# Input halves before squares, two tiles side by side, and 32x32 joins in a hybrid encoder block

### Which function is being tuned?

```python
n = rms_norm(h, g_mix)
proj = n @ w_in                      # b_a, c_a, x_a, qkv, z, beta/alpha, gates
y_a = c_a * dwconv_centred(b_a * x_a, conv_a)
qkv = silu(dwconv_centred(qkv, conv_qkv))          # 4 heads of 128
# both directions, chunks of 64:
kb, vb = k * beta, v * beta
a = where(strict, (kb @ k.T) * decay, 0)
t_inv = triangular_solve(eye + a, eye)             # the inverse that is built here
u, w = t_inv @ vb, t_inv @ (kb * exp(g))
# scan over the 8 chunks with state S, then
o = rms_norm(o, g_dn_norm) * silu(z)
h = h + (sigmoid(g_a) * (y_a @ w_a_out) + sigmoid(g_dn) * (o @ w_dn_out)) @ w_o
h = h + square(relu(rms_norm(h, g_ffn) @ w_ff1)) @ w_ff2
h = h + sigmoid(rms_norm(h, g_ple) @ w_ple_gate) * (p @ w_ple_proj)
out = rms_norm(h, g_final)
```

### What does the change do?

Five things are changed.

- The squares leave the first stage. `two_parts(j)` makes only the halves of two input blocks, `square(j)` comes later, and VectorE adds the squares instead of GpSimd. The scaling of the small weights goes ahead of the first halves.
- The first weight slab is fetched and split by halves of the depth (`first_split`), for tiles 0 and 1 at once, and the two tiles take turns, two units each. The small products and the norm follow them; the second slab is fetched ahead of the large masks.
- In tiles 6 and 7 the turn of the value tile two back (`tokens`) stands after five units, not after two, and the fill ahead of the inverse has 14 units for 12.
- The root for the key lengths (`key_roots`, on ScalarE) stands before the matrices are made.
- Each `join` is made of products of 32x32 tiles straight from `xt_c`, two or four for a set, where it was one 64x64 product for each half of a set from the widened `tri_x`. X^T is widened only after the last join.

```diff
     ahead = [("split", i + 1)] if 0 < i < KV_TILES - 1 and i != H + 1 else []
     early = [("tokens", i - 2)] if i >= H + 2 else []
     late = [("tokens", i - 1)] if 2 < i <= H else []
-    return [*units[:2], *ahead, *early, *units[2:7], *late, *units[7:], ("kv_norm", i), ("kv_conv", i)]
-START_FILL, INVERSE_FILL, MAPS_FILL, SCAN_FILL = 12, (2, 1), 1, 2
+    return [*units[:2], *ahead, *units[2:5], *early, *units[5:7], *late, *units[7:], ("kv_norm", i), ("kv_conv", i)]
+START_FILL, INVERSE_FILL, MAPS_FILL, SCAN_FILL = 14, (2, 1), 1, 2
 OWN_MAPS = NB
 MAPS_AT = {0: 0, OWN_MAPS: 1, 1: 2, 2: 3, 3: 4}
 def make_schedule():
-    s = [("squares", 0), ("split", 0), ("squares", 1), ("squares", 2), ("squares", 3), ("split", 1)]
-    beside = {1: {1: [("sums",)], 5: [("norm",), ("kv_norm", 0), ("kv_conv", 0), ("own_norm",)], 7: [("small", 0), ("small", 1)]},
-              2: {k: [("small", k + 2)] for k in range(KD - 2)},
-              3: {1: [("make_ident32",)], 3: [("tokens", 0)], 5: [("tokens", 1)], 7: [("spread", 0), ("spread", 1), ("gate_sums",)]},
+    s = [("two_parts", 0), ("square", 0), ("first_split", 0, 0), ("first_split", 1, 0), ("two_parts", 1),
+         ("first_split", 0, 1), ("first_split", 1, 1), ("two_parts", 2), ("two_parts", 3), *(("square", j) for j in range(1, 4))]
+    for k in range(0, KD, 2):
+        s += [("kv", i, k + n) for i in range(2) for n in range(2)]
+        if k == KD - 2:
+            s[-2:-2] = [("sums",)]
+    s += [("small", 0), ("small", 1), ("norm",), ("split", 2), *(("small", k) for k in range(2, KD)),
+          ("kv_norm", 0), ("gates_in",), ("kv_norm", 1), ("kv_conv", 0), ("kv_conv", 1), ("own_norm",)]
+    beside = {3: {1: [("make_ident32",)], 3: [("tokens", 0)], 5: [("tokens", 1)], 7: [("spread", 0), ("spread", 1), ("gate_sums",)]},
               4: {1: [("decay", 0), ("decay", 1)]}}
-    for i in range(H):
+    for i in range(2, H):
         steps = project(i)
-        if i == 0:
-            del steps[-2:]
         if i == 2:
-            steps[-2:] = [("gates_in",), ("kv_norm", i), ("kv_conv", i), ("log_decays",)]
+            steps.append(("log_decays",))
         for st in steps:
             s.append(st)
             if st[:2] == ("kv", i):
...
     upto(("tokens", H - 1))
     s += [("kk", 0), ("kk", 1)]
     upto(("kv", H, KD - 1))
-    s += [("key_factors",), ("make_k", 0), ("make_k", 1)]
+    s += [("key_factors",), ("key_roots",), ("make_k", 0), ("make_k", 1)]
     upto(("kv_norm", H))
-    s += [("split", H + 2), ("seed",), ("level", 1), ("first_inverse",), ("key_lengths",)]
+    s += [("split", H + 2), ("seed",), ("level", 1), ("key_lengths",)]
     fill(START_FILL)
     for l in range(1, GROW):
         for what in ("grow", "join"):
...
             sp.dma_start(cols[:], cols_in).then_inc(cols_in_s, 16)
             (first, second), (from_first, from_second) = (
-                [t.rearrange("p (k n) -> p k n", k=KD)[:, :, i * P:(i + 1) * P] for i in range(2)]
-                for t in (slab(0), stream[0]))
+                [t[:, i * (SLAB // 2):(i + 1) * (SLAB // 2)] for i in range(2)] for t in (slab(0), stream[0]))
             for i in range(4):
                 sp.dma_start(xn[:, 2 * i:2 * i + 2, :], x_in[:, 2 * i:2 * i + 2, :]).then_inc(x_in_s[i], 16)
                 if i == 0:
                     sp.dma_start(first, from_first).then_inc(head_s, 16)
+                elif i == 1:
+                    sp.dma_start(second, from_second).then_inc(slab_s[SLOT[0]], 16)
             sp.dma_start(masks[:, 0:P], masks_in[:, 0:P]).then_inc(ident_s, 16)
-            sp.dma_start(second, from_second).then_inc(slab_s[SLOT[0]], 16)
+            load(1)
             sp.dma_start(masks[:, P:], masks_in[:, P:N_KEPT]).then_inc(masks_in_s, 16)
-            load(1)
             sp.dma_start(h_t[:], x_own).then_inc(own_in_s, 16)
             sp.dma_start(p_t[:], p_own).then_inc(p_in_s, 16)
             for s in LOADS[2:SLOTS_A]:
...
             def kv(i, k):
-                if k == 0:
+                if i < 2:
+                    if k % H == 0:
+                        pe.wait_ge(flo_s, 2 * (k // H) + i + 1)
+                    pe.wait_ge(nlo_s, k + 1)
+                elif k == 0:
                     wait_split(pe, i)
-                    if i >= 2:
-                        pe.wait_ge(kvn_s, i - 1)
-                if i == 0:
-                    pe.wait_ge(nlo_s, k + 1)
+                    pe.wait_ge(kvn_s, i - 1)
                 w = slice(k * P, (k + 1) * P)
                 first_k, last_k = k == 0, k == KD - 1
                 for a in range(2):
...
                         last = mm(compact_bank(at)[half(e), i, :], lhs(half(e), i), rhs(half(e), i), start=True, stop=True)
                 return last
+            def blocks(g, lhs, rhs, turn=0):
+                for i in range(g * GS, (g + 1) * GS):
+                    for t in range(4) if i < NB * H else (2, 3):
+                        last = mm(compact_bank(g)[quarter(t ^ turn), i - g * GS, :], lhs[quarter(t), i, :],
+                                  rhs[quarter(t), i, :], start=True, stop=True)
+                return last
             def sets_of(m, g):
                 return lambda rows, i: m[rows, g * GS + i, :]
...
             def join(g, l):
                 pe.wait_ge(gev_s[g], l)
-                pe.wait_ge(tri_s[g], l)
-                chunks(g, g, sets_of(tri_x, g), sets_of(g_c, g)).then_inc(join_s[g], 1)
+                if l > 1:
+                    pe.wait_ge(xt_s[g], l - 1)
+                blocks(g, xt_c, g_c).then_inc(join_s[g], 1)
             def cross(g):
                 pe.wait_ge(n_s, GROW)
...
             def cross2(g):
                 pe.wait_ge(gev_s[g], GROW)
                 pe.wait_ge(xt_s[g], GROW - 1)
-                for i in range(g * GS, (g + 1) * GS):
-                    for t in range(4) if i < NB * H else (2, 3):
-                        last = mm(compact_bank(g)[quarter(t ^ 1), i - g * GS, :], g_c[quarter(t), i, :],
-                                  xt_c[quarter(t), i, :], start=True, stop=True)
-                last.then_inc(gap_s[g], 1)
+                blocks(g, g_c, xt_c, turn=1).then_inc(gap_s[g], 1)
             def four(o, lhs, rhs, start=True, stop=True):
                 for h in range(H):
...
                 act.wait_ge(x_in_s[j], 16)
                 for k in (2 * j, 2 * j + 1):
                     A(n_hi[:, k, :], xn[:, k, :], ACT.Copy, scale=gain(k)).then_inc(nhi_s, 1)
+            def square(j):
+                for k in (2 * j, 2 * j + 1):
                     if k > SQ_BUFS:
                         act.wait_ge(ssq_s, k - SQ_BUFS)
                     A(sq_x[:, 0 if k == 0 else 1 + (k - 1) % SQ_BUFS, :], xn[:, k, :], ACT.Square).then_inc(sqx_s, 1)
+            def first_split(i, h):
+                if h == 0:
+                    act.wait_ge(head_s, 16)
+                else:
+                    wait_slab(act, 0)
+                A(by_depth(kv_hi, i)[:, depths(h)], kv_weights(i)[:, depths(h)], ACT.Copy).then_inc(fhi_s, 1)
             def norm():
                 act.wait_ge(var_s, 1)
...
             def join(g, l):
                 act.wait_ge(join_s[g], l)
                 A(of_group(x_c, g), compact_bank(g), ACT.Copy).then_inc(x_s[g], 1)
-                widen(g, l + 1)
-            def widen(g, l):
-                if l == 1:
-                    act.wait_ge(seed_s, 1)
-                else:
-                    act.wait_ge(xt_s[g], l - 1)
-                for h in range(2):
-                    last = A(of_group(tri_x, g)[:, :, quarter(h)], of_group(xt_c, g), ACT.Copy, scale=in_half[h])
-                last.then_inc(tri_s[g], 1)
-            def first_inverse():
-                for g in range(GROUPS):
-                    widen(g, 1)
+                if l == GROW - 1:
+                    act.wait_ge(xt_s[g], l)
+                    for h in range(2):
+                        last = A(of_group(tri_x, g)[:, :, quarter(h)], of_group(xt_c, g), ACT.Copy, scale=in_half[h])
+                    last.then_inc(tri_s[g], 1)
             def decayed_keys():
...
                 link(V.scalar_tensor_tensor(t, t, -0.5, x, ALU.mult, ALU.mult))
                 return V.scalar_tensor_tensor(to, t, 1.5, root, ALU.add, ALU.mult)
-            def squares(j):
+            def two_parts(j):
+                if j == 0:
+                    dve.wait_ge(cols_in_s, 16)
+                    w16 = cols[:, C_W16:C_W16 + KD * 16].rearrange("p (k n) -> p k n", k=KD)
+                    V.tensor_tensor(w16, w16, over(small_cols(C_GMIX, KD), 16), ALU.mult).then_inc(w16_s, 1)
                 for k in (2 * j, 2 * j + 1):
                     dve.wait_ge(nhi_s, k + 1)
                     V.scalar_tensor_tensor(n_lo[:, k, :], xn[:, k, :], gain(k), n_hi[:, k, :].bitcast(F32), ALU.mult,
                                            ALU.subtract).then_inc(nlo_s, 1)
+            def square(j):
+                for k in range(max(2 * j, 1), 2 * j + 2):
```

(67 more changed lines are left out.)

### What does the profiler show before the change?

The page is one execution under the profiler, slowest core; times in us unless marked ns, Lnnn a source line. Parts: engine busy times, 40 slices in busy tenths (PEclk is TensorE's granted clock), DMA queues, the critical chain, the costliest instruction groups (busy, mean ns, idle before and its releaser), DMA issues.

```text
span 329.5 us, 5783 instructions; the slowest of 8 cores (321.9 to 329.5 us)
## 1 busy us (share of the span) xinstructions
PE 279.6 (85%) x2482; PEld 174.4 (53%) x2482; DVE 124.3 (38%) x264; ACT 104.5 (32%) x226; POOL 20.4 (6%) x26
## 2 busy tenths in 40 slices
PE   0659999993699999899999999988899986877753
PEld 0649999793699856446575555643333322212212
DVE  1593548598646363144327333220210000000222
ACT  4650359944504421652321115310212100000141
POOL 1480003000000100000031000000000000000000
PEclk9985999998579999999979999999999999879996
DMA  7999021030030099967193899999999999999900
GB/s 173 299 350 331 39 74 60 0 129 0 2 129 2 15 327 305 346 289 258 68 306 140 263 303 334 341 346 344 349 342 352 334 341 330 330 352 333 348 14 32
DMA packets 13193, 74.40 MB, mean 226 GB/s; under 512 B 1264, under 2 KB 3952, under 8 KB 4720
## 3 DMA queue, kind: packets, MB, share of 16 engines
q1 hardware_dynamic: 13168, 74.03, 66.4%
HBM read 73.77 MB, written 0.26 MB: 225 GB/s over the span
## 4 chain that ended last, share of the span: by engine, by line
PE 55%; DMA 21%; DVE 13%; ACT 8%; issue 2%; SPq 1%; DVEq 0%; ACTq 0%
PE dense L990 21%; DMA ring_b<-stream 10%; DMA ring_c<-stream 8%; PE extra L787 7%; PE dense L719 4%; DMA xn<-x_in 3%; PE dense L720 3%; PE dense L721 3%; PE extra L845 3%; DVE n_lo L1342 3%; PE extra L889 2%; PE dense L1006 2%; PE extra L819 2%; PE extra L732 1%; PE extra L879 1%
## 5 line engine op out<-in xcount | busy, mean ns | idle before, releaser
L719 PE MATMUL dense<-n_hi,kv_hi 128*128 128x264 f32 x128 | 43.6, 341 | 15.0 <-DVE kv_lo L553 12.2
L720 PE MATMUL dense<-n_lo,kv_hi 128*128 128x264 f32 x128 | 39.6, 309 | 0.0
L721 PE MATMUL dense<-n_hi,kv_lo 128*128 128x264 f32 x128 | 39.6, 309 | 0.0
L719 PEld LDWEIGHTS dense<-n_hi,kv_hi 128*128 128x128 f32 x128 | 27.4, 214 | 17.4 <-DVE kv_lo L553 13.0
L990 PE MATMUL dense<-ring_b,k_t 128*64 128x512 f32 x88 | 26.5, 597 | 2.4 <-DMA ring_b<-stream 1.4
L720 PEld LDWEIGHTS dense<-n_lo,kv_hi 128*128 128x128 f32 x128 | 27.6, 215 | 0.3 <-issue 0.2
L721 PEld LDWEIGHTS dense<-n_hi,kv_lo 128*128 128x128 f32 x128 | 27.4, 214 | 0.0
L990 PE MATMUL dense<-ring_a,k_t 128*64 128x512 f32 x72 | 24.8, 594 | 0.6 <-issue 0.6
L990 PE MATMUL dense<-ring_b,k_tok 128*64 128x512 f32 x56 | 19.0, 597 | 4.9 <-DMA ring_b<-stream 4.9
L990 PE MATMUL dense<-ring_a,k_tok 128*64 128x512 f32 x48 | 20.6, 677 | 2.3 <-DMA ring_a<-stream 2.3
L990 PE MATMUL dense<-ring_a,n_own 128*64 128x512 f32 x72 | 20.2, 610 | 1.6 <-ACT conv_t L1256 1.6
(11 more groups left out here) (302 smaller groups left out, 455.4 us busy)
## 6 DMA issues: line engine op xcount, KB each, us to landing
ring_b<-stream SPq DMA_DIRECT2D x29, 1024.0 KB, 15.2
ring_a<-stream SPq DMA_DIRECT2D x28, 1024.0 KB, 14.5
ring_c<-stream SPq DMA_DIRECT2D x6, 1024.0 KB, 14.0
a_wide<-stream SPq DMA_DIRECT2D x3, 1024.0 KB, 17.7
xn<-x_in SPq DMA_DIRECT2D x4, 528.0 KB, 9.6
ring_a<-stream SPq DMA_DIRECT2D x2, 512.0 KB, 8.9
masks<-masks_in SPq DMA_DIRECT2D x1, 800.0 KB, 12.4
h_t<-x_own SPq DMA_DIRECT2D x1, 256.0 KB, 11.7
```

Source lines behind the costliest of these rows:

```text
L719: mm(o, kv_hi[:, i % 2, w], n_hi[:, k, t], start=first_k, stop=False)
L720: mm(o, kv_hi[:, i % 2, w], n_lo[:, k, t], start=False, stop=False)
L721: last = mm(o, kv_lo[:, i % 2, w], n_hi[:, k, t], start=False, stop=last_k)
```

### What were the times without the change?

| what | value |
|---|---|
| median of 3 runs | 329.96 us (328.89 to 331.4) |
| the profiled execution's own time | 331.32 us |
| its span on the slowest core | 329.5 us (all cores 321.9 to 329.5 us) |
| TensorE matmul busy | 279.6 us (85%) |
| VectorE busy | 124.3 us (38%) |
| ScalarE busy | 104.5 us (32%) |
| GpSimd busy | 20.4 us (6%) |
| DMA | 74.40 MB, mean 226 GB/s |
| TensorE in 0 to 10.9 us / 10.9 to 30 us | no matmul busy / 15.35 of 19.10 us |
| DMA share in 150 to 175 us / 200 to 330 us | 0.60 / 0.87 |

### Faster or slower?

The edit cost 1.1% of the run time.

| | before | after |
|---|---|---|
| median of all runs | 329.51 us | 333.81 us |
| ratio | | 1.0112, 95% interval 1.0081 to 1.0142 |
| span of the profiled execution, slowest core | 329.5 us | 331.9 us |
| start of the last matmul pass of the last value tile, median of 8 cores | 109.8 us | 99.1 us |
| end of the inverse, median of 8 cores | 146.7 us | 146.1 us |

The kernel became 1.1% slower, where 319.3 us had been forecast. The lead of more than 10 us that the start and the value tiles do give is all lost between the last value tile and the end of the inverse. By the medians the two kernels are level there and at the end (the median core ends at 326.3 us before and 326.7 us after); why the slowest core is slower than level was not tried. Some executions of every kernel show a lower clock on a whole die and take longer; ratios are taken from the others alone.

A forecast was written before the change was run, and what follows sets the result against it. The prediction took the kernel as bound by VectorE's making of low halves, TensorE's idle gap ahead of tile 4, and TensorE in the inverse; 5.5 + 1.2 + 2.3 + 1.7 = 10.7 us gained, so 319.3 us, range 314 to 325.

The forecast's parts named there:

- Input halves ahead of the squares, tiles 0 and 1 in turn: At the start, low halves no longer wait behind squares; tile 2 bound at 42 to 44 us, about 5.5 us gained.
- The gap ahead of tile 4's turn: TensorE's idle time there: 1.2 us from table load and widening, 2.3 us from three units; about 4 us of gap stays.
- Joins of 32x32 tiles: In the inverse, where TensorE is the chain: some 1.1 us a join against 1.28 us, about 1.7 us for eight.
- The gain should pass to the end: Late stretch, bound by the weight stream: its slots come free by the value tiles' end, so 10.7 us gained gives 319.3 us.
- The rival that the forecast named: New wait ahead of tile 3 and VectorE's 7 added adds drop the clock; 48 or more matmuls double: 334 us; slower 0.04.

### Why was the prediction wrong?

The forecast was 319.3 us (314 to 325) and the kernel took 333.81 us; before it took 329.51 us.

The main cause. The forecast summed four gains (5.5 us from the start, 1.2 and 2.3 us ahead of tile 4, 1.7 us from the joins) and took for granted that the late stretches only pass them on. The failed step is the last term, the joins: it counted a join by the time of its passes alone, 1.1 us for 80 small ones where 40 had taken 1.28 us, and put their instructions at nothing. The passes did get that fast, but they doubled the instructions of a join, and TensorE ran out of instructions. While the weight stream held the DMA engines at a share of about 1.0, blocks of 16 KB of instructions came late, and TensorE stood still three times, two of them in mid-product, for 3.08, 2.86 and 1.54 us on core 2 and at the same instructions on all cores, each time going on 1.3 to 1.4 us after the block's packet ended (1.09 to 1.55 us over all cores). Behind the first two its clock fell to 0.50, and a product of 40 passes took 2.35 us instead of 1.35. With the joins alone put back to 64x64 products the kernel took 0.9843 of the time before (326.78 us), against 1.0112 with them. With the small joins kept and the stream cut to a few per cent of its bytes, the stalls went, the clock held at 1.00 and the stretch from the last value tile to the end of the inverse fell from 46.7 to 35.4 us, less than the 36.8 us of the kernel before. With 64x64 joins it took 37.9 us with the full stream and 37.6 us without it. So neither the small form nor the stream alone costs much there; the two together cost some 11 us. In the kernel with the small joins the three packets began 34 to 163 instructions later in TensorE's program with the full stream than with the thin one, the first of them on all cores only when TensorE had already started the last instruction before the stop: the stream held them up. The stalls and the slow clock behind them account for the gain of 10.7 us that was lost by the end of the inverse (146.1 us for 146.7, medians of the cores); of the slowest core's further 4 us the cause stays open.

Point by point:

- Input halves ahead of the squares, tiles 0 and 1 in turn: forecast 5.5 us at tile 2. Measured 2.6 us (norm of tile 2 at 45.86 us, before at 48.43). The mechanism was right, TensorE was busy for 15.83 us of the 16.10 from 10.9 us on; the size was off because the chain then ran through TensorE at the clock of 0.52, which the forecast did not count on there: the small products took 7.1 us for 128 passes from 27.8 to 37.0 us, with the norm's spreading between them, and the convolutions of tiles 0 and 1 wait for them. On the median of the cores, where the clock fell for less time, tile 2's norm went from 46.0 to 42.4 us: the forecast place (42 to 44 us) was met there, but from a start 2.4 us earlier than core 2's, so the gain was 3.6 us. Why the clock fell, with TensorE busy for 14.00 of the 14 us, was not tried.
- The gap ahead of tile 4's turn: forecast to shrink to about 4 us with the clock still down behind it, worth 1.2 and 2.3 us. The gap shrank from 8.03 to 4.57 us on all cores, as forecast, and on core 2 the clock was back at 1.00 by 85.3 us, where it had been at 0.50 until 94 us. So this term was under-sized: from tile 2's norm to the last value tile the median core took 56.7 us where it had taken 62.8 us. With the joins put back, so by the other changes alone, the last value tile came at 101.0 us where it had come at 109.8 us (medians of the cores): 8.8 us ahead, where 9.0 us had been forecast. That the sum came out is luck, one term too large and one too small. With the small joins it came at 99.1 us.
- Joins of 32x32 tiles: forecast 1.7 us for eight; its own figures, 1.28 us and 1.1 us a join, give 1.4. Without the stream the stretch from the last value tile to the end of the inverse is 2.2 us shorter than with 64x64 joins; the form was judged rightly and its instructions were left out.
- "The gain should pass to the end": it does, once the inverse keeps it. In six kernels with the full stream the median core ended 179.3 to 180.5 us after its inverse, whether that ended at 135.4 or at 147.2 us. The rival that the forecast named, a clock fallen at the start with 334 us as its time, is near the measured 333.81 us by chance: the clock did fall there (0.52 on core 2 from 27 to 41 us, 0.79 before), and still the last value tile came 10.7 us earlier.
- The slowest core counts, and the clock makes the cores differ. With 64x64 joins the median core ended at 319.5 us and the slowest at 325.0; there the clock was 0.72 in two early stretches. That, and not the mean gain, kept this version at 326.8 us.

What was in the trace before and was not read: the forecast rests on rows of core 2 alone. Core 0 of the kernel before has, inside the last cross step, the only step then in 32x32 form:

```profile
143.28 0.25 PE L813 MATMUL extra<-ring_c 32*32 32x32 f32 x5 [0.41 <-issue]
```

An idle time of 0.41 to 0.87 us put down to issue stands inside that step on four of the eight cores, with the stream running, and each ends 1.30 to 1.62 us after the end of a packet of the instruction queue. That was the sign that one dense step was already at the edge, and eight more were to come.

Still open: why the packets are asked for so short a time ahead, what the 1.09 to 1.55 us between a packet's end and the restart are, and how many instructions in what time are too many. The padded kernel (64x64 joins with as many tiny products ahead of them, ratio 1.0158) brought the stalls back only in part, 2.4 us on the median core where the changed kernel had 5.8, and most of its loss is the padding's own 0.79 us for 40 passes.

### What carries over to other kernels?

Cost a step in small tiles by its instructions as well as by its passes: 64 passes in 0.87 us are 128 instructions with their weight loads, and here the stream of weights held up the blocks they come in. Place such steps where the DMA share is low, or keep the larger tiles where it is near 1.0, and count a stall of TensorE with the slow stretch behind it. Look for idle time put down to issue in the middle of a product, on every core and not on the slowest alone: it is no wait of the program, and the queue of instruction packets in the trace tells whether it is this.

### What did the hardware show that was not expected?

- TensorE stopped for 1.0 to 3.1 us at the same three instructions on all eight cores, and on core 2 a 16 KB packet of the instruction queue ended 1.3 to 1.4 us ahead of each restart. With the DMA share at 0.06 none of the stops was left, and the same packets began 34 to 163 instructions earlier in TensorE's program.
- On core 2 the granted clock fell to 0.50 behind a stop of 3.08 us and was back at 1.00 by 127 us; it was also 0.52 from 27 to 41 us with TensorE busy for all of the 14 us.
- Products of 32x32 tiles with a single column took 0.79 us for 40 passes, and 64 passes with 32 columns 0.87 us: fewer columns made a pass no shorter.
